# Mixer output, layer norms and first query product by tiles, with the first search and gathers ahead of the second tile

## The edit

The mixer's output is taken by quarters (tile and half of the heads, in MIX_ORDER), GpSimd multiplies the gain into the gates beforehand, and the product with w_out, the layer norms, h2, its transposes and the first query product go tile by tile. VectorE searches the first head of tile 0 ahead of the second tile's modulated rows; the fourth query product (wq3) goes behind the first head's rows on TensorE, and its read-outs go there on ScalarE. The jobs of the banks are allotted in the new order, and each norm has its own places in stat; these lines are left out.

```diff
+MIX_ORDER = ((0, 0), (0, 1), (1, 1), (1, 0))
...
-        for name, n in [("o", 4), ("T_mix", 4), ("out", 4), ("T_h2", 4), ("keys", 1)] + [
-                        x for n in range(4) for x in ((f"wq{n}", 2), (f"skey{n}", 2))]:
+        for name, n in [("o", 4), ("T_mix", 4), ("out", 4), ("T_h2", 4), ("keys", 1), ("wq0t0", 2), ("skey0t0", 2),
+                        ("wq0t1", 2), ("skey0t1", 2), ("wq1", 2), ("skey1", 2), ("wq2", 2), ("skey2", 2),
...
         for n in range(4, 12):
             weights(f"ada{n}", A["w_ada"][0], n * WIDE, WIDE, jobs[f"ada{n}"])
         for n in range(2):
-            weights(f"out{n}", A["w_out"][0], n * WIDE, WIDE, jobs["out"] + 2 * n + 1)
+            weights(f"out{n}", A["w_out"][0], n * WIDE, WIDE, jobs["out"] + 2 + n)
         for n in range(4):
-            weights(f"wq{n}", A["peer_w_query"][0], n * WIDE, WIDE, jobs[f"wq{n}"] + 1)
+            weights(f"wq{n}", A["peer_w_query"][0], n * WIDE, WIDE, jobs[f"wq{n}" if n else "wq0t1"] + 1)
         weights("ssm_in", A["ssm_w_in_2"][0], 0, WIDE, jobs["ssm_in"] + 1)
...
+
+
+            pool.wait_ge(load_gain, 32)
+            for g, name in enumerate(("hg", "gg")):
+                for t in range(TT):
+                    wait_read_out(pool, jobs[name] + t)
+                    z = gate_out[:, t, WIDE * g:WIDE * (g + 1)].rearrange("p (h c) -> p h c", h=4)
+                    mark(pool, pool.tensor_tensor(z, z, gain[:, g:g + 1, :].to_broadcast([P, 4, P]), ALU.mult), gained)
...
         def pe_experts(pe):
-            pe_transpose(pe, "mix", o_mix, 2)
...
+
+            def turn_mix(i):
+
+                t, g = MIX_ORDER[i]
+                pe.wait_ge(tok_ready, tok_no["mix"] + i + 1)
+                job = jobs["T_mix"] + 2 * t + g
+                wait_bank_free(pe, job)
+                for b in range(4):
+                    last = nc.tensor.transpose(ps(job)[:, b * P:(b + 1) * P],
+                                               o_mix[:, t, (4 * g + b) * P:(4 * g + b + 1) * P], ident[:])
+                last.then_inc(full(job), 1)
+
+            def mix_out(t, ks):
+
+                for n in range(2):
+                    job = jobs["out"] + 2 * t + n
+                    if ks[0] == 0:
+                        wait_bank_free(pe, job)
+                    for k in ks:
+                        if t == 0 and k % HALF == 0:
+                            wait_weights(pe, tile_no[f"out{n}"] + k // HALF)
+                        last = mm(ps(job)[:, :], mixT[:, k, t * P:(t + 1) * P], wtile(tile_no[f"out{n}"] + k // HALF)[:, k % HALF, :],
+                                  k == 0, k == KC - 1)
+                    if ks[-1] == KC - 1:
+                        last.then_inc(full(job), 1)
+
+            turn_mix(0)
+            wait_read_out(pe, jobs["T_mix"])
+            mix_out(0, list(range(HALF)))
+            turn_mix(1)
+            turn_mix(2)
+            wait_read_out(pe, jobs["T_mix"] + 1)
+            wait_read_out(pe, jobs["T_mix"] + 3)
+            mix_out(0, list(range(HALF, KC)))
+            turn_mix(3)
+            wait_read_out(pe, jobs["T_mix"] + 2)
+            mix_out(1, list(range(KC)))
             job = jobs["keys"]
             wait_bank_free(pe, job)
             pe.wait_ge(load_keys, 16)
             nc.tensor.transpose(ps(job)[:, 0:P], keys_raw[:, 0, :], ident[:])
             nc.tensor.transpose(ps(job)[:, P:2 * P], keys_raw[:, 1, :], ident[:]).then_inc(full(job), 1)
-            wait_transposed(pe, "h2", 0, 2)
-            wait_read_out(pe, jobs["keys"])
-            for n in range(4):
-                pe_feature(pe, jobs[f"wq{n}"], tile_no[f"wq{n}"], KC, 4, L, lambda k: h2T[:, k, :], 2)
-
-                for j in range(2):
-                    wait_read_out(pe, jobs[f"wq{n}"] + j)
-                for t in range(TT):
-                    job = jobs[f"skey{n}"] + t
+            for m in range(2):
+                wait_weights(pe, tile_no["wq0"] + m)
+            for t in range(TT):
+                pe.wait_ge(tok_ready, tok_no["h2"] + t + 1)
+                for g in range(2):
+                    job = jobs["T_h2"] + 2 * t + g
                     wait_bank_free(pe, job)
                     for b in range(4):
-                        last = mm(ps(job)[:, b * P:(b + 1) * P], qT[:, 4 * n + b, t * P:(t + 1) * P],
-                                  keysT[:, b % 2, :], True, True)
+                        last = nc.tensor.transpose(ps(job)[:, b * P:(b + 1) * P],
+                                                   h2[:, t, (4 * g + b) * P:(4 * g + b + 1) * P], ident[:])
                     last.then_inc(full(job), 1)
+                wait_transposed(pe, "h2", t, 1)
+                wait_read_out(pe, jobs["keys"])
+
+                def query(b):
+
+                    job = jobs[f"wq0t{t}"] + b // 2
+                    if b % 2 == 0:
+                        wait_bank_free(pe, job)
+                    for k in range(KC):
+                        last = mm(ps(job)[:, (b % 2) * P:(b % 2 + 1) * P], wtile(tile_no["wq0"] + k // HALF)[:, k % HALF, b * P:(b + 1) * P],
+                                  h2T[:, k, t * P:(t + 1) * P], k == 0, k == KC - 1)
+                    if b % 2 == 1:
+                        last.then_inc(full(job), 1)
+
+                def key_scores(h):
+
+                    wait_read_out(pe, jobs[f"wq0t{t}"] + h)
+                    job = jobs[f"skey0t{t}"] + h
+                    wait_bank_free(pe, job)
+                    for c in range(2):
+                        last = mm(ps(job)[:, c * P:(c + 1) * P], qT[:, 2 * h + c, t * P:(t + 1) * P], keysT[:, c, :], True, True)
+                    last.then_inc(full(job), 1)
+
+                query(0)
+                query(1)
+                query(2)
+                key_scores(0)
+                query(3)
+                key_scores(1)
+            pe_queries(pe, 1)
+            pe_queries(pe, 2)
+
+        def pe_queries(pe, n):
+
+            pe_feature(pe, jobs[f"wq{n}"], tile_no[f"wq{n}"], KC, 4, L, lambda k: h2T[:, k, :], 2)
+            for j in range(2):
+                wait_read_out(pe, jobs[f"wq{n}"] + j)
+            for t in range(TT):
+                job = jobs[f"skey{n}"] + t
+                wait_bank_free(pe, job)
+                for b in range(4):
+                    last = mm(ps(job)[:, b * P:(b + 1) * P], qT[:, 4 * n + b, t * P:(t + 1) * P],
+                              keysT[:, b % 2, :], True, True)
+                last.then_inc(full(job), 1)
 
         def pe_gather(pe):
             for q in range(GROUPS):
                 pe_add_rows(pe, q)
+                if q == 0:
+                    pe_queries(pe, 3)
...
         def act_experts(act):
-            norm_sqrt(act, "head", 1.0 / P)
...
+
+            def mix_transposed(i):
+
+                t, g = MIX_ORDER[i]
+                job = jobs["T_mix"] + 2 * t + g
+                wait_bank_full(act, job)
+                x = ps(job)[:, :].rearrange("p (k t) -> p k t", k=4)
+                if g == 0:
+                    ins = act.activation(mixT[:, 0:4, t * P:(t + 1) * P], x, ACT.Copy)
+                else:
+                    w = P // ROWS
+                    for k in range(4):
+                        o = mixT[:, 4 + k, :].rearrange("p (r w) -> p w r", r=ROWS)[:, t * w:(t + 1) * w, :]
+                        ins = act.activation(o, x[:, k, :].rearrange("p (w r) -> p w r", r=ROWS), ACT.Copy)
+                        if k < 3:
+                            step(act, "act", ins)
+                read_out(act, ins, job)
+
+            norm_sqrt(act, "head0", 1.0 / P)
+            norm_sqrt(act, "head1", 1.0 / P)
+            mix_transposed(0)
+            norm_sqrt(act, "head2", 1.0 / P)
             gamma, beta = A["ln_gamma"][0], A["ln_beta"][0]
             load_row_pair(act, row_a, gamma[0:1, :], beta[0:1, :], load_rows)
             act.dma_start(keys_raw, A["peer_sub_keys"][0].rearrange("s n d -> n s d")).then_inc(load_keys, 16)
-            norm_sqrt(act, "post1", 1.0)
-            norm_sqrt(act, "mod2", 1.0)
-            act_transposed(act, "h2", h2T, 2)
+            norm_sqrt(act, "head3", 1.0 / P)
+            mix_transposed(1)
+            mix_transposed(2)
+            mix_transposed(3)
+            norm_sqrt(act, "post1_0", 1.0)
+            norm_sqrt(act, "mod2_0", 1.0)
             job = jobs["keys"]
             wait_bank_full(act, job)
             read_out(act, act.activation(keysT, ps(job)[:, 0:2 * P].rearrange("p (a b) -> p a b", a=2), ACT.Copy), job)
-            for n in range(4):
-                for j in range(2):
-                    job = jobs[f"wq{n}"] + j
+            for t in range(TT):
+                for g in range(2):
+                    job = jobs["T_h2"] + 2 * t + g
                     wait_bank_full(act, job)
-                    read_out(act, act.activation(qT[:, 4 * n + 2 * j:4 * n + 2 * j + 2, :],
-                                                 ps(job)[:, :].rearrange("p (a b) -> p a b", a=2), ACT.Copy), job)
```

(181 more changed lines are left out.)

## What the kernel has to compute

```python
mix = concat(head_rms_merge(a, hg_norm) * silu(..), head_rms_merge(b, gla_norm) * silu(..))  # 8 heads of 128
x = layer_norm(ALPHA * x + g1 * (mix @ w_out), ln_gamma[0], ln_beta[0])
h = layer_norm(x) * (1 + sc2) + sh2
...
def peer(h):                                   # by tokens
    q = h @ w_query                            # 8 heads, 2 halves of 128
    s1, s2 = q[:, :, 0] @ k1.T, q[:, :, 1] @ k2.T
    v1, i1 = top_k(s1, 16); v2, i2 = top_k(s2, 16)
    top_s, idx = top_k of the 256 sums v1 + v2, 16 per head
    g = softmax(top_s)
    act = gelu(expert_u[idx] . h)              # rows of 1024 floats, gathered
    return sum over heads and k of g * act * expert_v[idx]
x = layer_norm(ALPHA * x + g2 * peer(h), ln_gamma[1], ln_beta[1])
```

## The kernel as it stood

| | |
|---|---|
| median of 3 runs | 1976.2 us |
| profiled execution, its time | 1980.74 us |
| its span | 1978.9 us |
| mean granted clock of TensorE | 0.865 |
| TensorE busy | 1555.8 us (79%) |
| VectorE busy | 1167.0 us (59%) |
| ScalarE busy | 617.1 us (31%) |
| GpSimd busy | 560.6 us (28%) |
| gathers (queue q0) | 73728 packets, 268.47 MB |

### Profiler output for the unedited kernel

How to read it: one execution, slowest core, us unless ns; L and a number is a source line. 1 busy time by engine, 2 the same in 40 slices (tenths; PEclk the granted TensorE clock), 3 DMA queues, 4 the chain that set the end, 5 groups by cost and what they waited for, 6 DMA issues and landing times. The chain is left out here.

```text
span 1978.9 us, 17751 instructions
## 1 busy us (share of the span) xinstructions
PE 1555.8 (79%) x6307; PEld 1020.7 (52%) x6307; DVE 1167.0 (59%) x2088; ACT 617.1 (31%) x959; POOL 560.6 (28%) x559
## 2 busy tenths in 40 slices
PE   6899989965958667777567739577699967669997
PEld 1445466643833223333223314455599856659985
DVE  2433237644636777677777576496576447746743
ACT  2588252210122122221224231101344334434432
POOL 0100000000447777777777776000000004000000
PEclk9799998766979878888878879889799979679999
DMA  9022234402589999999999998300555533124551
GB/s 346 6 80 85 100 114 140 158 24 85 194 292 354 401 410 408 403 409 407 365 388 408 384 361 331 128 0 24 188 181 183 175 128 130 43 85 148 182 194 52
DMA packets 156000, 420.21 MB, mean 212 GB/s; under 512 B 19100, under 2 KB 19964, under 8 KB 155912
## 3 DMA queue, kind: packets, MB, share of 16 engines
q0 software_dynamic: 73728, 268.47, 35.0%
q1 hardware_dynamic: 71576, 140.84, 21.1%
q10 hardware_dynamic: 10608, 9.77, 1.5%
HBM read 417.98 MB, written 1.05 MB: 212 GB/s over the span
## 5 line engine op out<-in xcount | busy, mean ns | idle before, releaser
L665 PE MATMUL bank<-arena 128*128 128x512 f32 (+7 forms) x1768 | 479.6, 447 | 147.1 <-ACT arena L1409 96.3
L665 PEld LDWEIGHTS bank<-arena 128*128 128x128 f32 (+2 forms) x1768 | 296.0, 222 | 334.3 <-issue 202.2
L665 PE MATMUL bank<-ring,arena 128*128 128x512 f32 x736 | 341.9, 625 | 113.2 <-ACT arena L1409 76.4
L665 PEld LDWEIGHTS bank<-ring,arena 128*128 128x128 f32 x736 | 147.2, 202 | 304.1 <-issue 242.4
L625 POOL DMA_INDIRECT arena<-in_peer_u,arena x144 | 159.2, 1106 | 493.4 <-DVE arena L2130 447.8
L1721 DVE TENSOR_TENSOR w_split<-ring,w_split 128x2048 fp32r<-128x2048 f32 (+1 forms) x78 | 175.7, 2253 | 186.9 <-ACT w_split L1566 186.2
L1721 DVE TENSOR_TENSOR arena<-arena 128x512 f32<-128x512 f32 (+7 forms) x281 | 211.2, 765 | 85.9 <-ACT arena L1291 43.1
L2140 DVE SCALAR_TENSOR_TENSOR arena<-arena 128x1024 f32<-128x1024 f32 x144 | 175.0, 1226 | 81.8 <-DMA arena<-in_peer_u,arena 78.2
L1566 ACT ACTIVATE w_split<-ring 128x2048 fp32r<-128x2048 f32 (+1 forms) x78 | 146.5, 1878 | 194.0 <-PE bank L665 188.1
L665 PE MATMUL bank<-x_high,w_split 128*128 128x256 f32 x1024 | 188.7, 287 | 4.0 <-DVE x_low L1721 4.0
L665 PE MATMUL bank<-arena,ring 128*128 128x256 f32 (+1 forms) x608 | 173.2, 447 | 6.7 <-ACT arena L1245 2.1
(11 more groups left out here) (243 smaller groups left out, 1394.3 us busy)
## 6 DMA issues: line engine op xcount, KB each, us to landing
ring<-in_mlp_w SPq DMA_DIRECT2D x64, 1024.0 KB, 5.5
ring<-in_w_ada SPq DMA_DIRECT2D x24, 1024.0 KB, 7.5
ring<-in_w_in SPq DMA_DIRECT2D x16, 1024.0 KB, 7.6
ring<-in_peer_w_query SPq DMA_DIRECT2D x8, 1024.0 KB, 6.3
ring<-in_att_w_in SPq DMA_DIRECT2D x8, 1024.0 KB, 5.1
ring<-in_w_out SPq DMA_DIRECT2D x4, 1024.0 KB, 6.3
arena<-in_norm_g ACTq DMA_DIRECT2D x8, 512.0 KB, 4.6
ring<-in_att_w_out SPq DMA_DIRECT2D x4, 1024.0 KB, 5.0
```

The costliest lines, as they stand in the source:

```text
L665: return nc.tensor.matmul(o, lhsT, rhs, start=first, stop=last)
```

## Timing with the edit

Run time went down by 1.3%.

The kernel after takes 1956.15 us (median of 4 runs, 1952.95 to 1960.0) beside 1980.08 for the kernel before in the same measurement. The ratio is 0.9866, with a 95% interval from 0.9839 to 0.9893: 1.1 to 1.6% faster. The profiled execution has a span of 1958.2 us, 20.7 less than before.

What follows compares the result with a forecast made beforehand. Transfers bound the kernel from the first expert-row gathers to about 1190 us. The third product's end near 519, not 539.5, and the fourth's 16.6 us off the chain bring the weights about 36 us earlier: 1940 us, between 1926 and 1961.

Steps and rivals of the forecast that it cites:

- The gathers are bound by the transfers, and an earlier start is kept: Expert-row gathers, to about 1190 us: DMA engines full at 407 GB/s, so an earlier point of unbroken gathering is kept.
- By tiles, the modulated rows of the second tile end near 475 and the third product near 519: Ahead of the gathers: second tile's rows end near 475, not 485.7; third query product near 519, not 539.5.
- The first gather is worth less than its lead: Start of gathers: first leaves near 472, not 518.71, but isn't worth 46 us; GpSimd waits some 28 us for slots.
- The weights near 542: First head's gate weights, which release the added rows: near 542 instead of 578.64, about 36 us earlier.
- The fourth product leaves the chain, worth 16.6 us: Ahead of the first gate weights: the fourth query product and its scores leave the chain; products start 16.6 us apart.
- The 18 slots about hide the product among the rows: Behind the first head's rows: the fourth product costs TensorE 17 us, which the 18 slots should about hide.
- the way to the other side: Fourth product among the rows delays second head's weights and slots; gathers lose all they won: 1978 us (within 1%: 0.07).
- Later stages only shift: Later stages of the kernel: they were to move in time only; no size given.

## Afterwards

### Why the prediction was right, and which steps were wrong

The forecast was 1940 us, 36 less than before, in a range from 1926 to 1961; the kernel takes 1956.15 us, 0.9866 of the time before. The direction held, and so did the mechanism of the tiles: an earlier point from which the gathers run on is kept to the end. But two things that the sum put at nothing cost time: the issue of parameter loads on ScalarE, which grew by 16.4 us and so used up the 16.6 us of the fourth query product's move, and that product among the rows, 9.8 us. By the trace the lead at the last gather is put together so: 24.1 us from the third query product, 16.6 from the fourth, less 16.4 lost in the issue of loads, less 9.8 lost among the rows, and 8.0 that came back late: 22.5, where 22.9 were measured. That the last two about cancel is luck, since nothing shows where the 8.0 us came from; and the time lies in the range although about a third of the forecast gain is missing.

**Main cause.** The kernel gains because work by tiles brings the first gathers, the second and third query products and the first softmax forward, and so the gate weights of the first head; the weights release the slots from which the gathers run on, and the gathers fill the DMA engines (406 GB/s after, 407 before). The weights come at 554.34 and not 578.64 us. With the fourth query product put back ahead of the rows, so that only the work by tiles was left, the kernel took 1952.59 us, 0.9851 of the time before with an interval from 0.9801 to 0.99: the same gain, within that interval. The earlier softmax alone wasn't enough: with the fourth product moved alone it came 16.7 us earlier and the weights not at all.

**The gathers are bound by the transfers, and an earlier start is kept: right.** The clearest case is the work by tiles without the fourth product among the rows: its lead was 22.4 us at the 35th gather, the first behind GpSimd's stop, and 25.4 at the last of the 512. In the kernel after the lead of 24.3 us at the 35th gather and the span's fall of 20.7 lie close together in part by luck, since it fell to 14.9 in between. With the loads issued by SyncE in place of ScalarE, on top of the change, the stop vanished and the kernel took 1934.14 us, 0.9755 of the time before.

**By tiles, the modulated rows of the second tile end near 475 and the third product near 519: right, a little cautious.** They end at 471.3 and 515.4.

**The first gather is worth less than its lead: right.** It left at 468.44 (forecast 472), and then GpSimd waited 17.91 and 11.97 us for the slots that hold the second and third products' weights (forecast some 28 together).

**The weights near 542: wrong by 12 us.** The sum took the way from the end of the query products to the weights as fixed, and put the late weights down to the read-outs of the four products. But in the kernel before these ended at 559.6 us, and of the 19.0 us from there to the weights 15.29 were the issue of two row loads and ten parameter loads, between ScalarE's first and second softmax. In the kernel after this took 31.70 us. The first softmax came 40.7 us earlier, the weights only 24.3. Earlier query products put the loads into the stretch in which the gathers are at full pace. Taking the ten loads away shows it: with them issued by SyncE, at a time when the gathers stood, the weights came at 530.56 and the time fell to 1934.14 us. (Some 5 us of that may be the DMA engines' time for the loads, which moved with them; this is an estimate from the share of that time in the two traces.) The kernel before was held by them too: there the same edit alone brought 1962.2 us, 0.9917 of the time.

**The fourth product leaves the chain, worth 16.6 us: wrong, it was worth nothing that can be told.** Moved behind the rows alone, in the kernel before, it made the first softmax 16.7 us earlier, the weights not at all (579.04 against 578.64, since the issue grew to 32.35 us), and the kernel slower, 1.0065 of the time with an interval from 1.0035 to 1.0095. Even with the loads on SyncE, where the weights do gain 15.2 us by it, the times of the two placements (1934.14 and 1938.25 us) can't be told apart.

**The 18 slots about hide the product among the rows: wrong by 10 us.** It ran from 585.02 between the first and the second head's rows; the second head's weights came at 605.86, GpSimd stopped for 3.47 us, the next gathers waited for TensorE's rows, from 606 to 640 us the DMA engines were only 87% busy, and the lead fell from 24.7 to 14.9 us between the third and the fourth head's first gathers. In the kernel before, the same move cost 9.5 us at the same place. So the way to the other side that the prediction named, that the product holds back the second head's weights and slots, happened in part.

**Later stages only shift: right within 2.2 us behind the gathers, not shown for the gathers themselves.** From the last gather to the end it took 754.4 us before and 756.6 after. From the fourth head's first gather to the last of all it took 552.6 us before and 544.6 after. In five more kernels that were run, whose programs hardly differ there, it took 542.8 to 550.7, so these 8 us may be the spread between executions; the cause is open.

Moving the loads to SyncE changed the issuing engine and the time of issue together, and which of the two counts wasn't tried apart. "Trainium Kernel Development and Optimization" of the Trainium skill says under Key Constraints that transfers issued by SyncE, ScalarE and GpSimd all run on the same 16 DMA engines, so that issuing from several of them saves only the issue time. The trace agrees as far as it goes: what ScalarE was spared is the 31.70 us between two softmaxes, which became 0.90, and the loads' packets were moved to another time, not saved.

### What to carry to other kernels

Transfers issued by an engine that also computes are part of its chain, and their price isn't fixed: look at what the DMA engines are doing at the new time before carrying a duration over from the old one. When a chain is shortened by moving work, look for the next thing on the same engine that waits for something else; here a product of 16.6 us left, and the issue of the loads took its place almost to the microsecond. Work moved behind a release isn't free either, if the engine it lands on makes the next release.

### What the runs showed of the hardware

The second of two like loads (ssm_b_im, 128 KB) took 7.93 us to issue in the kernel before, 12.46 after and, issued by SyncE in a lull of the gathers, 5.44, while the first took 0.40, 0.40 and 0.39. "Perfetto Trace Analysis" of the Trainium skill, under What "DMA-bound" means, calls such a window on the issuing engine's track descriptor generation and not data movement. The traces here agree that it isn't the movement of the one load, since its twin of the same size took 0.40 us, but the length differs with what the DMA engines carry at the time.

In the four kernels in which ScalarE issued the loads (before, after, after with the fourth product ahead, before with it behind the rows), the issue ended 9.9 to 11.6 us behind the end of the last gather's instruction before the stop, whenever it began: it began at 561.35, 520.63, 539.90 and 544.68 us and ended at 576.6, 552.3, 554.2 and 577.0, with the last gather's end at 565.7, 540.6, 543.3 and 567.1. So the end seems tied to the gathers and not to the start, which would make 16.7 us of earlier start worth nothing. The two long issues, 31.70 and 32.35 us, bear this reading; the two short ones, 15.29 and 14.36, began less than 5 us ahead of that gather's end and are not far above what the issue takes without any gather, as SyncE took 10.8 us for the ten loads ahead of the first one (508.27 to 519.04, in the kernel before with the loads moved). What holds the issuing engine wasn't tried.

The ten loads' packets are small. Between 520 and 553 us after, ScalarE's transfers were 5906 packets for 1.68 MB and took 23.4% of the DMA engines' time, beside 2687 packets for 9.76 MB of gathered rows with 76.1%. With the ten loads on SyncE the two row loads were left there, 288 packets for 1.05 MB and 8.3%. So the ten loads were, as an estimate, some 5600 packets for 0.6 MB and 15% of that time.
